# Reordering the attention stage of a hybrid decoder step: page scores, compressed blocks, page values and key loads

## What was changed

- The ring order becomes: `cmp_p` at number 16, input panel 5 at 17, `ada1(4)` and `ada1(5)` at 18 and 19. POOL loads `cmp_p` ahead of input panel 5. PE does the prompt's compression rows once panel 4 is there, in front of and between the halves of panel 5; the second layer's result goes to bank 5, the hidden rows to a buffer of their own (`hgp`).
- PE's pair turns move one step back: `ada1(2)` stands before `pair_turn(0)`, `ada1(3)` before `pair_turn(1)`, `ada1(4)` and `ada1(5)` before `pair_turn(3)`.
- DVE's score units are dealt out anew, and units 26 to 31 move into the head loop, one behind each `pair_log(i)` for `i` = 4 to 9.
- The samples' MoBA softmax moves from the head loop into the output projection. All eight `moba_pv` rounds stand behind the output projection, with `w1_first(0)` to `w1_first(2)` behind rounds 1, 3 and 5.
- The selected key units of odd number are issued by POOL (`odd_keys`), behind `w1_0` panels 4 and 5; the odd value units move forward to behind panels 7, 8, 9 and `out_s` 0. SP issues only the even ones.
- `w1_first` stands after every third key unit (chunks 3 to 10), then 11; chunks 12 to 16 among the value units, 17 behind the window values.

```diff
-SEQ = dict(ada0=0, cmp=6, cmp_p=19)
-W_IN_SEQ, ADA1_SEQ = (7, 8, 10, 12, 14, 16), (9, 11, 13, 15, 17, 18)
+SEQ = dict(ada0=0, cmp=6, cmp_p=16)
+W_IN_SEQ, ADA1_SEQ = (7, 8, 10, 12, 14, 17), (9, 11, 13, 15, 18, 19)
...
-            nsa_units(KV_SK, 256, lambda r, u: pages_at(r * 32 + u * 4, 4), range(KVS))
+            nsa_units(KV_SK, 256, lambda r, u: pages_at(r * 32 + u * 4, 4), range(0, KVS, 2))
...
+            def odd_pages(seq, col, found):
+                pool.wait_ge(kv_free[seq % KVS], seq // KVS + 1)
+                for g in range(4):
+                    pool.dma_start(kv[:, seq % KVS, g * P:(g + 1) * P], selected[found[g], :, col:col + P].rearrange("n p c -> (n p) c")
+                                   ).then_inc(odd_full[seq % KVS], 16)
...
             for j in range(10):
                 load_rows("w1_0", j, w1)
-            for u in range(1, KVS, 2):
-                odd_values(u)
+                if j == 4:
+                    odd_keys(1, 3, 5, 7, 9)
+                elif j == 5:
+                    odd_keys(11, 13, 15)
+                elif j == 7:
+                    odd_values(1, 3)
+                elif j == 8:
+                    odd_values(5, 7)
+            odd_values(9, 11, 13)
             for i in range(4):
                 load_rows("out_s", i, w_out)
                 if i == 0:
-                    for u in range(KVS + 1, 2 * KVS, 2):
-                        odd_values(u)
+                    odd_values(15)
...
             w_in_prompt(3, 1)
+            ada1(2)
             pair_turn(0)
-            ada1(2)
+            w_in_samples(4)
+            w_in_prompt(4, 0)
             pair_values(0)
             pair_scores(1)
-            w_in_samples(4)
-            w_in_prompt(4, 0)
+            w_in_prompt(4, 1)
+            ada1(3)
             pair_turn(1)
...
+            pair_turn(2)
+            pe.wait_ge(N.gelu_ev, 3)
+            w_in_prompt(5, 1)
+            pe.wait_ge(N.z_ev, 16)
+            second_layer(bank[5], 1, 8, 8)
+            pair_values(2)
+            pair_scores(3)
+            ada1(4)
+            ada1(5)
+            pair_turn(3)
...
             for i in range(4, 12):
                 if i < 11:
                     pair_scores(i + 1)
-                if i == 5:
-                    sums_max(0, m1, own_m)
-                elif i == 6:
-                    sums_spread(0)
-                elif i == 8:
-                    sums(0, own_m)
                 pair_turn(i)
                 cmp_probs_turn(i)
-                if i >= 8:
-                    moba_pv(i - 8)
                 pair_values(i)
-                if i == 4:
+                if i == 10:
...
+            for r in range(KVS):
+                moba_pv(r)
+                if r in (1, 3, 5):
+                    w1_first(r // 2)
...
-                    if n % 2 == 0:
-                        w1_first(n // 2 - 1)
+                    if n % 3 == 0:
+                        w1_first(n // 3 + 2)
...
-            score(8, 16)
+            score(8, 14)
             dve.wait_ge(N.bias_back, 16)
             pair_log(0)
-            score(16, 18)
+            score(14, 15)
             pair_scale(0)
-            score(18, 20)
+            score(15, 20)
             dve.wait_ge(N.z_stored, 16)
             pair_log(1)
-            score(20, 22)
+            score(20, 21)
             pair_scale(1)
...
+                if i < 10:
+                    score(22 + i, 23 + i)
+                elif i == 10:
+                    dve.wait_ge(N.scored, 33)
+                    cp(m1[:, 0:1], s_raw[:, 0:1]).then_inc(N.moba_scored, 1)
+            gate_logits()
+            soft_max(0, s_log, 8)
```

More of the change, by code:

```diff
@@ L1820, in _ @@
             z_prompt(5, 0)
+            act.wait_ge(N.pb_mm, 3)
+            for kind in range(2):
+                last = f(hgp[:, 16 * kind:16 * kind + 16], bank[4][:, 256 + 16 * kind:272 + 16 * kind], ACT.Gelu_apprx_tanh,
+                         bias=pbias[:, kind:kind + 1])
+            last.then_inc(N.gelu_ev, 1)
             pair_evac(2)
```

277 lines of the change are left out of this document (132 added, 145 removed).

## The computation

```python
gate = jnp.einsum("bqhd,bnhd->bhqn", qc, k_mean)      # MoBA block choice
logits = jnp.einsum("bqhd,bhqjsd->bhqjs", qc, kg) * SCALE + bias
p = masked_softmax(logits, mask)
o_moba = jnp.einsum("bhqm,bhqmd->bqhd", p, vg)
```

## The kernel as it stood

| | us |
|---|---|
| median of 3 runs | 1259.18 |
| lowest, highest | 1249.34, 1266.54 |
| profiled execution | 1255.95 |
| its span | 1254.3 |
| PE, DVE, ACT, POOL busy | 1058.9, 413.8, 259.0, 147.9 |
| weight loads of PE (beside PE) | 773.9 |
| mean granted TensorE clock | 0.894 |
| data moved | 231.47 MB, mean 185 GB/s |

### Its profile

The page is one execution under the profiler, slowest core; times in us unless marked ns, Lnnn a source line. Parts: engine busy times, 40 slices in busy tenths (PEclk is TensorE's granted clock), DMA queues, the critical chain, the costliest instruction groups (busy, mean ns, idle before and its releaser), DMA issues.

```text
span 1254.3 us, 22262 instructions
## 1 busy us (share of the span) xinstructions
PE 1058.9 (84%) x9060; PEld 773.9 (62%) x9060; DVE 413.8 (33%) x890; ACT 259.0 (21%) x557; POOL 147.9 (12%) x184
## 2 busy tenths in 40 slices
PE   5858999695589979964887999996579979999998
PEld 2636633253454657843675777885558858887887
DVE  0334159777453222100002955206930120000000
ACT  2233122134133022300112100734011121110000
POOL 1100001001000000032112122100112101111110
PEclk9778989797559989976899999997579989999999
DMA  9782538969107854634658888343448524444341
GB/s 318 271 279 75 166 134 313 335 246 317 60 1 233 270 161 141 202 107 134 230 189 273 238 298 300 128 135 103 137 137 278 168 88 147 139 162 134 134 156 45
DMA packets 109266, 231.47 MB, mean 185 GB/s; under 512 B 18864, under 2 KB 51440, under 8 KB 109081
## 3 DMA queue, kind: packets, MB, share of 16 engines
q0 software_dynamic: 43040, 164.74, 39.4%
q1 hardware_dynamic: 63194, 61.48, 15.3%
q10 hardware_dynamic: 2944, 3.99, 1.0%
HBM read 226.88 MB, written 7.48 MB: 187 GB/s over the span
## 4 chain that ended last, share of the span: by engine, by line
PE 64%; DMA 13%; issue 7%; DVE 7%; ACT 5%; SPq 2%; POOLq 1%; POOL 1%; ACTq 0%; DVEq 0%
PE psum L1382 15%; PE psum L1374 9%; PE psum L1245 8%; DMA sb_ring<-in_mlp_w 5%; PE psum L689 4%; PE psum L876 3%; PE psum L1605 3%; PE psum L836 2%; PE psum L1160 2%; DMA sb_arena<-in_cache_moba_kv 2%; DMA sb_ring<-in_s_w_glu 2%; DMA sb_arena<-in_cache_nsa_kv 2%; ACT sb_arena L1969 2%; DVE sb_ring L2274 1%; PE psum L1084 1%
## 5 line engine op out<-in xcount | busy, mean ns | idle before, releaser
L1382 PE MATMUL psum<-sb_arena,sb_ring 128*128 128x264 f32 x1024 | 231.5, 387 | 6.7 <-DMA sb_ring<-in_mlp_w 2.8
L1382 PEld LDWEIGHTS psum<-sb_arena,sb_ring 128*128 128x128 f32 x1024 | 193.4, 190 | 41.6 <-issue 5.8
L1245 PE MATMUL psum<-sb_hT,sb_ring 128*128 128x256 f32 (+1 forms) x512 | 129.8, 414 | 10.5 <-DMA sb_ring<-in_mlp_w 10.5
L689 PE MATMUL psum<-sb_cst,sb_arena 128*128 128x128 f32 (+4 forms) x457 | 78.9, 311 | 54.3 <-DVE sb_arena L2262 14.5
L1374 PE MATMUL psum<-sb_hT,sb_ring 128*128 128x264 f32 x512 | 117.0, 393 | 6.6 <-ACTq L1980 6.6
L1245 PEld LDWEIGHTS psum<-sb_hT,sb_ring 128*128 128x128 f32 x512 | 104.0, 207 | 29.7 <-DMA sb_ring<-in_mlp_w 12.1
L1374 PEld LDWEIGHTS psum<-sb_hT,sb_ring 128*128 128x128 f32 x512 | 99.2, 194 | 24.1 <-ACTq L1980 6.7
L689 PEld LDWEIGHTS psum<-sb_cst,sb_arena 128*128 128x128 f32 (+4 forms) x457 | 56.4, 156 | 76.4 <-issue 21.4
L876 PE MATMUL psum<-sb_ring,sb_hT 128*128 128x512 f32 (+1 forms) x192 | 82.0, 578 | 0.0
L876 PEld LDWEIGHTS psum<-sb_ring,sb_hT 128*128 128x128 f32 x192 | 36.0, 194 | 45.3 <-issue 43.8
L1605 PE MATMUL psum<-sb_sq,sb_ring 128*128 128x264 f32 x256 | 58.2, 386 | 0.5 <-DMA sb_ring<-in_s_w_glu 0.5
(11 more groups left out here) (446 smaller groups left out, 1275.0 us busy)
## 6 DMA issues: line engine op xcount, KB each, us to landing
sb_ring<-in_mlp_w POOLq DMA_DIRECT2D x76, 1024.0 KB, 6.1
sb_arena<-in_cache_moba_kv SPq DMA_DIRECT2D x128, 256.0 KB, 5.6
sb_ring<-in_attn_ada_w POOLq DMA_DIRECT2D x6, 2048.0 KB, 15.5
sb_ring<-in_mlp_ada_w POOLq DMA_DIRECT2D x6, 2048.0 KB, 11.2
sb_ring<-in_ssm_ada_w POOLq DMA_DIRECT2D x12, 1024.0 KB, 6.9
sb_ring<-in_mlp_ada_w POOLq DMA_DIRECT2D x12, 1024.0 KB, 7.1
sb_ring<-in_attn_w_in POOLq DMA_DIRECT2D x5, 2048.0 KB, 15.7
sb_arena<-in_cache_nsa_kv SPq DMA_DIRECT2D x64, 128.0 KB, 6.8
```

Of the source, the lines that this page charges most:

```text
L689: return nc.tensor.transpose(out, in_, ident[0:rows, 0:rows])
L1245: last = mm(w1_bank(m)[:, 0:cols], w[:, 256 * k + c:256 * k + c + P], hT[:, k, 0:cols], start=(k == 0), stop=(k == KC - 1))
L1382: last = mm(bank[2 * pair + c][:, 0:T], w[:, 256 * f + P * c:256 * f + P * c + P], actT[:, 8 * j + f, :], start=(j == 0 and f == 0), stop= ...
```

## Measured

The kernel now needs 3.8% less time.

Four executions of the changed kernel had a median of 1208.67 us (1202.63 to 1219.66), four of the kernel before 1258.45: a ratio of 0.9616, 95% interval 0.9518 to 0.9714. Two later batches gave 0.9604 [0.9555, 0.9654] and 0.9555 [0.9516, 0.9593] for the same kernel. The forecast was 1223.0, its range 1203 to 1246. The profiled execution took 1205.8 us, its span 1204.1, at a mean clock of 0.925.

A forecast was written before the change was run, and what follows sets the result against it. No engine bounds the middle: PE's chain is broken by DVE's queue order, a late load and page-load issue. Gains 20 + 10 + 8 = 38, less two, give 1220 us profiled, 1223 against the median, range 1203 to 1246.

The forecast's parts named there:

- Part 1: Scores and compressed blocks, 178 to 324 us: first head scores at 304 and not 323.7, gain 20, ends 7 and 24.
- The step at the first pair: Before the first pair's transposes: score units dealt out anew remove PE's 12.5 us wait whole, 0 to 6 left at worst.
- The load of the compression weights: Slot 16 instead of 19: asked for about 232 and not at 282.25, so the 5.8 us wait goes.
- The new wait: Before pair 3's turn: PE out of work at 280, weights ready at 288.8 behind DVE's late norm; some 9 us.
- Part 2: Head loop, 324 to 407 us: 73 us taken where it took 82.9, gain 10, ends 3 and 16.
- 67 if the last four run at 6.3 us: Head loop: its time in us if the last four iterations run at the higher clock.
- Rival A: Head loop: clock rises early, perhaps by the second iteration; loop 60 us, 13 better than 73, total 1210; chance 0.15.
- Part 3: Output projection, page values, keys and selected values to chunk 19: 196 us, before 204; gain 8, ends -15 and 20.
- the rounds: Page values behind the projection: eight rounds at SP's pace with w1 chunks 0 to 2 inside, 57 us in the sum.
- Rival D: Page values: rounds run in series at 12.7 us, 100 us instead of 56, total 1267; chance 0.07.
- Rival B: Selected keys: odd units come no faster from POOL, keys 56 us instead of 36, 20 later, total 1243; chance 0.06.
- Rival C: DMA full in 230 to 270 us with 14 MB, so part 1 gives 6 and not 20; total 1237; chance 0.17.

The follow-up runs named there:

- e5: Changed kernel with only the order of DVE's score units around the first pair put back as before; one execution, 1232.56 us.
- e9: Changed kernel loading only the first 64 of 128 rows of each page of values, a measurement and not a version; one execution, 1213.74 us.
- e1b: Changed kernel with the last six score units put back ahead of the head loop, second run of it; median 1211.18 us against 1202.04.
- e6: Changed kernel with the last six score units ahead of the head loop and gate logits and samples' softmax back inside it; median 1223.09 us.
- e4: Changed kernel with the three w1 chunks between rounds of page values put behind the last round; median 1223.22 us.
- the control: The changed kernel unaltered, run again in the experiments' batch; median 1208.72 us, ratio to the kernel before 0.9604.
- e2: Changed kernel with all sixteen selected key units issued by SP again; median 1230.76 us against 1208.72 in the same batch.

## Afterwards

### Why the prediction was right, and where its steps were off

**Part 1, forecast 20, measured 19.2.** The step at the first pair was right: e5 brings its wait back, 9.6 us of it, and 13.1 us of the stage. The load of the compression weights was right too in that its wait is gone; no run prices it alone. The new wait that the text put at 9 us is there with 8.5, one instruction earlier than it was put, since ACT's evacuation of the ada panel queues behind the same exponentials. The first head scores were to start at 304; with the 8.8 us of the start taken off that is 295.2, and they start at 295.75.

**Part 2, forecast 10, measured 18.7.** The loop was taken at 73 us, between "80 all slow" and "67 if the last four run at 6.3 us". The failed step is this choice. The text put the clock's rise 26 us behind 312, that is 34 behind the first scores, and of ten traces with this loop six have it there (34.2 to 34.9), three at 24.9 to 25.2, and e9 at 16.0, where it fell again after 10 us. By its own working that leaves four fast iterations and 67 us; the 73 hedged against a rise that would not come. Fast iterations took 5.4 to 6.1 us (5.5 to 5.7 in e1b, which has no units there), and 7.1 to 7.3 where the clock returned to 0.5 for 3.4 us, which gives the 64. The mechanism was right: e1b shows that the units are covered but for 2.3 us, and e6 that a break for the softmax costs 8 to 13 us, its own 4.7 us wait and the later clock. Rival A, the early rise, had 60, and three traces have 60.6 to 61.8: so the early rise comes and goes between executions and is not an alternative to the forecast. Its own condition, a rise by the second iteration, was met once, in e9, and the loop took 67.5 us there, since the clock did not stay.

**Part 3, forecast 8, measured 0.9.** The projection was 34.1 for 34.5 and the keys 61.0 for 61. The failed term is the rounds, 61.7 us for 57. It was built on SP's pace alone, 7.6 us a round with the chunks beside it. That pace is right without the chunks (e4: 58.3 us); with them SP waits for slots, its gaps in the control go up to 9.45 us, and the rounds take 62.4. The selected values, the other term that was off, took 46.7 for 43, with one wait of 3.07 us for the odd unit 15 and a clock of 0.93 in the stage; the control, at a clock of 0.96, took 44.7. POOL issued its odd key units 3.7 us apart, not 4.4. The small gain of this part hides three large terms: from the end of the head loop to the first keys it lost 39.4 us (95.8 for 56.4), while the keys, with three chunks moved from them into the rounds, gave 11.3 (61.0 for 72.3) and the selected values 29.0 (46.7 for 75.7). Rival D, the rounds in series at 12.7 us, falls: 62 / 8 = 7.8, and e4 shows 7.9 of the chunks' 12.0 us in their shadow. Rival B falls with e2, by 23 us where it had 20. Rival C falls too: part 1 gave 19.2 and not 6, with the engines at 0.84 and 308 GB/s, though its 14 MB were near: 12.4 MB (an estimate, 309 GB/s over 40 us) moved between 230 and 270.

**Sum.** 50.2 us in the profiles and 50 in the medians against 36. Of the 14 missed, 8.8 are the start, which no changed instruction precedes and which the clock's first rise moves; 8.7 are the head loop; part 3 takes 7.1 back; the 2 us taken off for oversights and the 2.6 of the rest fill the remainder, with 0.8 too much in part 1. That the total lay in the range owes something to luck: two misses, the head loop and part 3, nearly cancel, and the early clock at the front was no part of the working.

### What to carry to other kernels

Price a moved step by the queue it leaves and the one it joins: here the two changes to who issues which pages, and when, were worth 20 and 23 us, more than any other step that was tested. Where work that needs loads is moved out of a stage, look at the DMA share of the stage it left and of the one it enters: 0.3 beside 0.84 says that part of it should go back, and three rounds put back gave 10 us. Before one limit is blamed for a pace, work out the others' pace too; two that lie close together make each removal look useless.

### What the runs showed of the hardware that was not expected

- The moments at which the granted clock changes come in groups, and the group differs between executions of the same instructions: 18.9 to 21.3 or 28.6 to 29.0 us for the first rise, 25 or 34 us after the first head scores for the one in the loop in nine traces of ten (16 in the tenth). The start varied by 8.6 us and the loop between these two groups by 3.3 (it took 67.5 and 72.0 in e9 and e5, where the clock fell again), as much as single edits here are worth.
- In the first 34 us of the head loop PE was busy 28.96 of 34.2 us at 1.2 GHz (granted 0.50); then it was given 2.4 GHz, with the same steps for each head on either side of the rise.
- A load of half the rows of a page (64 of 128) took SP 0.64 us to issue and one of all rows 0.50, while its landing fell from 5.5 to 2.8 us.
